# Expert weights in two transfers each, and four result buffers, in a mixture-of-experts backbone

### What does this kernel compute?

```python
def expert_block(args):
    t_blk, e = args
    xb = xt[t_blk]                                  # rows of the tokens routed to expert e
    g_, u_ = jnp.split(xb @ w_gu[e], 2, axis=-1)    # w_gu[e]: 1024 x 1024 (gate and up, 512 each)
    return (jax.nn.silu(g_) * u_) @ w_dn[e]         # w_dn[e]: 512 x 1024
...
y = y.reshape(cap, -1) * gate_buf[:, None].astype(y.dtype)
return jax.ops.segment_sum(y, tok_buf, num_segments=n_tok)
```

### What does the change do?

Every gate-and-up load becomes two transfers of 2 MB, the first for rows k 0 to 3 of each partition and the second for rows 4 to 7; a partition's run in DRAM goes from 32 KB to 16 KB. Each half has its own semaphore. TensorE waits for the first half ahead of k = 0 and for the second ahead of k = 4. The result buffers `yb` go from two to four, so that the copy of block t waits for the store of block t-4; GpSimd still issues a store only when the one before has landed. The small writes of the table to DRAM by which `yst` starts go from two to four.

```diff
-    gu_loaded = [sem(f"gu_loaded{s}") for s in range(3)]
+    gu_loaded = [[sem(f"gu_loaded{s}_{half}") for half in range(2)] for s in range(3)]
...
-    def load_gate_up(eng, layer, e, s, ks=GATE_UP):
+    def load_gate_up(eng, layer, e, s, halves=(LOW, HIGH)):
         src = e_w_gu[layer].rearrange("e (p k) n -> p e k n", p=P)
-        eng.dma_start(gu_w[s][:, ks, :].unsqueeze(1), src[:, bass.ds(e, 1), ks, :]).then_inc(gu_loaded[s], 16)
+        for half in halves:
+            ks = slice(half * KT // 2, (half + 1) * KT // 2)
+            eng.dma_start(gu_w[s][:, ks, :].unsqueeze(1), src[:, bass.ds(e, 1), ks, :]).then_inc(gu_loaded[s][half], 16)
...
-        a0 = PLACE["x"]
+        a0, YB = PLACE["x"], 4
...
-        yb = region(a0 + 1024, 2 * 256)
+        yb = region(a0 + 1024, YB * 256)
...
-                for row in range(2):
+                for row in range(YB):
                     pool.dma_start(tabd[row:row + 1, :], tab[0:1, :]).then_inc(yst, 16)
...
-                    pool.wait_ge(yst, (t + 2) * 16)
-                    pool.dma_start(quarters(ys, t), yb[:, bass.ds((t % 2) * 256, 256)]).then_inc(yst, 16)
+                    pool.wait_ge(yst, (t + YB) * 16)
+                    pool.dma_start(quarters(ys, t), yb[:, bass.ds((t % YB) * 256, 256)]).then_inc(yst, 16)
...
-                    pe.wait_ge(gu_loaded[s], gate_up_landed(layer, s, i))
                     for k in range(KT):
+                        if k % (KT // 2) == 0:
+                            pe.wait_ge(gu_loaded[s][2 * k // KT], (i + layer * N_OF[s] + 1) * 16)
...
                     act.wait_ge(yst, (t + 1) * 16)
-                    act.activation(yb[:, bass.ds((t % 2) * 256, 256)], bank[3][:, 0:256], ACT.Copy).then_inc(yc, 1)
+                    act.activation(yb[:, bass.ds((t % YB) * 256, 256)], bank[3][:, 0:256], ACT.Copy).then_inc(yc, 1)
```

More of the change, by code:

```diff
@@ L194, in hybrid_backbone @@
     ys = nc.dram_tensor("ys", (YROWS, D), F32, kind="Internal").ap()
-    tabd = nc.dram_tensor("tabd", (2, 2 * NE + 1), I32, kind="Internal").ap()
+    tabd = nc.dram_tensor("tabd", (4, 2 * NE + 1), I32, kind="Internal").ap()
     G = S2[:, :, 0:D]
@@ L1142, in hybrid_backbone @@
     N_OF = [len(range(s, NE, 3)) for s in range(3)]
[L1145 to L1152, removed]
-    def load_gate_up(eng, layer, e, s, ks=GATE_UP):
+    LOW, HIGH = 0, 1
+    def load_gate_up(eng, layer, e, s, halves=(LOW, HIGH)):
         src = e_w_gu[layer].rearrange("e (p k) n -> p e k n", p=P)
-        eng.dma_start(gu_w[s][:, ks, :].unsqueeze(1), src[:, bass.ds(e, 1), ks, :]).then_inc(gu_loaded[s], 16)
+        for half in halves:
+            ks = slice(half * KT // 2, (half + 1) * KT // 2)
+            eng.dma_start(gu_w[s][:, ks, :].unsqueeze(1), src[:, bass.ds(e, 1), ks, :]).then_inc(gu_loaded[s][half], 16)
     def load_down(eng, layer, e, s):
@@ L1164, in experts @@
         nt = len(tiles)
-        a0 = PLACE["x"]
+        a0, YB = PLACE["x"], 4
         xg, xT = region(a0, 256), region(a0 + 256, 256)
         sg, av, aT = (region(a0 + 512 + i * P, P) for i in range(3))
-        yb = region(a0 + 1024, 2 * 256)
-        both = region(a0 + 1536, 2, nt * B)
-        pick = region(a0 + 2048, nt, B)
+        yb = region(a0 + 1024, YB * 256)
+        both = region(a0 + 1024 + YB * 256, 2, nt * B)
+        pick = region(a0 + 1280 + YB * 256, nt, B)
         key = slot_key[:, :, 0:nt]
@@ L1210, in _ @@
                     pool.wait_ge(yc, t + 2)
-                    pool.wait_ge(yst, (t + 2) * 16)
-                    pool.dma_start(quarters(ys, t), yb[:, bass.ds((t % 2) * 256, 256)]).then_inc(yst, 16)
-                pool.wait_ge(yst, (n + 2) * 16)
+                    pool.wait_ge(yst, (t + YB) * 16)
+                    pool.dma_start(quarters(ys, t), yb[:, bass.ds((t % YB) * 256, 256)]).then_inc(yst, 16)
+                pool.wait_ge(yst, (n + YB) * 16)
             @block.tensor
@@ L1316, in _ @@
                     act.wait_ge(yst, (t + 1) * 16)
-                    act.activation(yb[:, bass.ds((t % 2) * 256, 256)], bank[3][:, 0:256], ACT.Copy).then_inc(yc, 1)
-                act.wait_ge(yst, (n + 2) * 16)
+                    act.activation(yb[:, bass.ds((t % YB) * 256, 256)], bank[3][:, 0:256], ACT.Copy).then_inc(yc, 1)
+                act.wait_ge(yst, (n + YB) * 16)
                 act.activation(sg[:, 0:1], eps[:], ACT.Copy).then_inc(yc, 1)
@@ L1721, in under_output0 @@
         load_gate_up(sp, 0, 0, 0)
-        load_gate_up(sp, 0, 1, 1, HIGH)
+        load_gate_up(sp, 0, 1, 1, [HIGH])
         load_down(sp, 0, 1, 1)
@@ L1726, in under_norm0 @@
         load_down(sp, 0, 0, 0)
-        load_gate_up(sp, 0, 1, 1, LOW)
+        load_gate_up(sp, 0, 1, 1, [LOW])
     def under_route0(sp):
@@ L1741, in under_norm1 @@
         load_down(sp, 1, 1, 1)
-        load_gate_up(sp, 1, 2, 2, LOW)
+        load_gate_up(sp, 1, 2, 2, [LOW])
     def under_route1(sp):
-        load_gate_up(sp, 1, 2, 2, HIGH)
+        load_gate_up(sp, 1, 2, 2, [HIGH])
         load_down(sp, 1, 2, 2)
```

### What did one profiled run look like?

The page is one execution under the profiler, slowest core; times in us unless marked ns, Lnnn a source line. Parts: engine busy times, 40 slices in busy tenths (PEclk is TensorE's granted clock), DMA queues, the critical chain, the costliest instruction groups (busy, mean ns, idle before and its releaser), DMA issues. The chain is left out here.

```text
span 1827.5 us, 33887 instructions
## 1 busy us (share of the span) xinstructions
PE 1324.5 (72%) x13500; PEld 843.2 (46%) x13501; DVE 608.0 (33%) x1528; ACT 402.1 (22%) x755; POOL 108.1 (6%) x132
## 2 busy tenths in 40 slices
PE   4899998796866666598977498976685655565554
PEld 2577876574433333354544376745442332333232
DVE  1778418744210111111111877088410100010002
ACT  2311114412211111122212413153121111111111
POOL 1000000000000000000002004100000000000001
PEclk8899999897988889899989699998797877777776
DMA  9575216315899999998862644352479999999992
GB/s 360 191 281 189 98 54 259 124 64 231 347 417 422 419 419 420 375 374 318 333 276 65 247 164 140 137 230 95 185 321 420 419 419 423 417 422 418 421 399 83
DMA packets 108311, 520.72 MB, mean 285 GB/s; under 512 B 16693, under 2 KB 17070, under 8 KB 99806
## 3 DMA queue, kind: packets, MB, share of 16 engines
q1 hardware_dynamic: 94338, 502.77, 68.5%
q0 software_dynamic: 13712, 17.11, 2.9%
q10 hardware_dynamic: 204, 0.07, 0.0%
HBM read 499.74 MB, written 20.06 MB: 284 GB/s over the span
## 5 line engine op out<-in xcount | busy, mean ns | idle before, releaser
L1239 PE MATMUL bank<-arena 128*32 128x256 f32 x5184 | 347.3, 427 | 119.2 <-DMA arena<-in_e_w_gu_dram 102.4
L1239 PEld LDWEIGHTS bank<-arena 128*32 128x32 f32 x5184 | 186.1, 124 | 280.0 <-DMA arena<-in_e_w_gu_dram 112.0
L1293 DVE TENSOR_TENSOR arena<-arena,bank 128x128 f32<-128x128 f32 x81 | 23.4, 288 | 776.0 <-ACT arena L1312 776.0
L249 PE MATMUL bank<-place_r 128*128 128x512 f32 x512 | 206.8, 404 | 15.0 <-DVE place_r L244 10.7
L250 PE MATMUL bank<-place_r 128*128 128x512 f32 x512 | 202.6, 396 | 0.0
L251 PE MATMUL bank<-place_r 128*128 128x512 f32 x512 | 202.0, 395 | 0.0
L1251 PE MATMUL bank<-arena 128*32 128x256 f32 x2592 | 199.2, 459 | 3.1 <-issue 2.3
L1317 ACT ACTIVATE arena<-bank 128x256 f32 x81 | 31.0, 383 | 614.3 <-DMA ys<-arena 539.4
L1244 PE MATMUL bank<-ident,arena 128*128 128x128 f32 x81 | 30.6, 377 | 171.4 <-DVE arena L1293 171.4
L1222 PE MATMUL bank<-S,arena 128*32 128x256 f32 x2096 | 131.0, 385 | 11.0 <-DVE arena L1278 11.0
L1251 PEld LDWEIGHTS bank<-arena 128*32 128x32 f32 x2592 | 92.2, 129 | 83.6 <-issue 52.7
(11 more groups left out here) (259 smaller groups left out, 1251.0 us busy)
## 6 DMA issues: line engine op xcount, KB each, us to landing
arena<-in_e_w_gu_dram SPq DMA_DIRECT2D x62, 4096.0 KB, 20.4
arena<-in_e_w_dn_dram SPq DMA_DIRECT2D x64, 2048.0 KB, 18.2
arena<-in_ada_w_dram SPq DMA_DIRECT2D x24, 2048.0 KB, 7.9
arena<-in_m_w_in_dram SPq DMA_DIRECT2D x8, 2048.0 KB, 8.5
arena<-in_d_w_in_dram SPq DMA_DIRECT2D x6, 2048.0 KB, 8.2
ys<-arena POOLq DMA_DIRECT2D x81, 128.0 KB, 14.3
ys<-S SPq DMA_DIRECT2D x1, 8192.0 KB, 33.6
arena<-in_e_w_gu_dram SPq DMA_DIRECT2D x4, 2048.0 KB, 12.5
```

Source lines behind the costliest of these rows:

```text
L249: pe.matmul(to, lh, rl, start=start, stop=False)
L1239: last = pe.matmul(bank[1][32 * q:32 * q + 32, 0:256], lhs, w[:, :, q * P:(q + 1) * P], start=(k == 0), stop=(k == KT - 1), skip_group_che ...
```

### What were the times without the change?

| what | before |
|---|---|
| time, median of 3 runs | 1827.14 us (1824.98 to 1830.38) |
| the profiled execution | 1829.21 us, span 1827.5 us |
| TensorE busy | 1324.5 us (72%) |
| DMA moved | 520.72 MB, mean 285 GB/s |
| gate-and-up transfers, 4096 KB | 62, 20.4 us from issue to landing |
| gate-and-up transfers, 2048 KB | 4, 12.5 us |
| down transfers, 2048 KB | 64, 18.2 us |
| stores of a block's result, 128 KB | 81, 14.3 us |

### Did it help?

The edit saved 2.7% of the run time.

The changed kernel takes 1778.49 us (median, 1777.93 to 1778.70) against 1828.76 us before (1824.98 to 1831.15): a ratio of 0.9727, 95% interval 0.9708 to 0.9745. Medians are over all executions; ratios leave out those over 1.5% above the fastest of their kernel, which are two of four with the split into lower and upper partitions and one of nine with even and odd ones (2528.5 us).

The account below looks back on a forecast made before the run. The prediction took both expert stages as bound by full DMA engines at about 420 GB/s, 15.0 us an expert, with stores a second chain of almost the same period. Sum: 1827 - 13 - 17 = 1797 us, range 1779 to 1814 us.

Parts of the forecast that it names:

- TensorE runs blocks behind the weights: Both expert stages: with two result buffers ScalarE waits for stores (319.6 us in layer 1), and TensorE with it (130.5 us).
- Layer 1, forecast 13 us: End of layer 1's experts: last down product about 5 us after the weights instead of some 20; 13 us counted.
- a backlog of stores: End of layer 1's experts: stores still to land, 5.0 us each, give back some of the gain.
- the 17 us for layer 0: Layer 0's later experts, several blocks each: the lag delays refills and idles DMA; 17 us counted, TensorE being partly nearly full.
- about 30 us of idle transfer: Layer 0, DMA slices from 731 to 914 us: short of 420 GB/s by about 30 us in all.
- Quicker stores: Result stores beside the weights: small packets alternate with 16 KB runs, landing in about 10 us, keeping four buffers from filling.
- The way to the other side: Gate-and-up loads: shorter runs move weights 6% slower, costing 38 us and ending at 1835 us; slower given 0.04.

### Why the gain was there, and why it was larger than forecast

**The main cause is the length of the runs.** The stores of the blocks' results share the DMA engines with the weights. With gate and up loaded in runs of 32 KB for each partition a store landed in 14.3 us, 9.9 of them between its first and its last packet; with runs of 16 KB it landed in 7.6, with 3.8 between the two. With the transfers halved and still only two result buffers the kernel took 1782.2 us, against 1829.3 before and 1778.5 with the whole change; with four buffers alone it took 1811.2. What decides is a pair of kernels that both have two result buffers, two transfers of 2 MB for each load and TensorE waiting for both ahead of its first product. With runs of 16 KB the kernel took 0.978 of the time before (1787.6 us) and stores landed in 7.3 us; with runs of 32 KB, over even and odd partitions, it took 0.997 (1823.0 us) and stores 14.2 us. So it is neither the number nor the size of the transfers.

**That TensorE runs blocks behind the weights because ScalarE's copy waits for stores was right.** ScalarE's waits for stores fell from 539.4 us to 52.5.

**Layer 1, forecast 13 us, gave 13.9.** The forecast had the last down product 20 us after the last weights before and 5 us after them with the change. From the landing of the last weights it was 17.4 us and is 2.0. Both parts of the change shorten the stage from 472.1 us: four buffers alone to 459.0, halves with two buffers to 459.8, both together to 458.2. The forecast gave this to the four buffers, with some of it given back to a backlog of stores. With the buffers alone most of it is given back, 10.2 us behind the stage; with the whole change the part behind it takes as long as before (26.3 us, 26.7 before).

**The step that failed is the 17 us for layer 0, which gave 40.8.** The forecast found about 30 us of idle transfer in the slices up to 914 us and took almost half off, as TensorE seemed nearly full there; and it had no term for the blocks that are left when the last weights of layer 0 are in. Layer 0, in us, up to the landing of the last weights and from there:

| kernel | first gate-and-up product to last weights | last weights to last down product |
|---|---|---|
| before | 495.4 | 43.4 |
| four buffers alone | 491.3 | 33.6 |
| two transfers, runs of 32 KB, two buffers | 489.7 | 43.1 |
| two transfers, runs of 16 KB, two buffers | 473.7 | 33.2 |
| the whole change | 466.0 | 32.0 |

- The idle transfer came back whole, 29.4 us for the 30 counted, and nothing had to come off. From 760 to 940 us TensorE was busy for 154.3 of 180 us with 2478 matmuls, 62.3 ns each; with the change it took 60.0 ns for one, from 760 to 880 us. So there were 25.7 us of idle time and 5.6 us that the low clock cost, taken at these 60.0 ns: 31 us of room. Four buffers alone brought back 4.1 of the 29.4 us; the shorter runs with two buffers 21.7.
- The missing term is 11.4 us: the work left after the last weights went from 43.4 to 32.0 us. About 490 matmuls were left there instead of 670. The lag that the forecast paid out at the end of layer 1 was there at the end of layer 0 too.
- The low clock was part of what looked full. Over layer 0's experts the mean granted clock went from 0.89 to 0.95 and the busy time of the same 6157 matmuls fell by 18 us, as the two rows below show (before, after). Before, six of the 48 blocks had a down product of 3.14 to 3.64 us, all from 742 us on; the others took 1.93, as all do after (1.2 and 2.4 GHz).

```profile
448.88:987.67 538.79, 414.97 (x6157) 223.07 (x6157) 79.84 (x282) 106.92 (x186) 31.81 (x46) 0.89 0.86 350
```

```profile
445.59:943.61 498.02, 396.64 (x6157) 217.14 (x6157) 79.75 (x282) 107.45 (x186) 31.12 (x45) 0.95 0.92 379
```

**Quicker stores, forecast at about 10 us each as a help to the four buffers, were the cause, and took 7.6.** The order was the wrong way round: the forecast priced the buffers, and the runs did most of it. The 7.6 us are the median of the kernel. From 700 to 900 us, where most of the gain of layer 0 arises, the median after is 10.3 us, which is the forecast's figure; before, the stores from 700 to 760 us took 14.2 to 15.0. In layer 1 it is shorter because a store that isn't late falls more often into the time when the down weights pass in packets of 4 KB: 67% of the weights' time beside a store's packets, against 27% before. Runs of 8 KB, against expectation, left the median landing at 7.2 us: 3.9 us pass ahead of a store's first packet whatever the runs, and an unhindered store needs 2.4 us for its packets.

**The way to the other side, slower weights through shorter runs, did not come.** They move at 418 to 421 GB/s with runs of 16 KB. Runs of 8 KB cost about 1% (415 to 416).

**Given back:** 7.6 us between the layers, of which 3.8 are stores that still have to land after the last product; the rest isn't explained.

What the early start on the first half brings stays below what could be measured: with both waits ahead of the first product, two buffers, the kernel took 1787.6 us (ratio 0.978, 0.973 to 0.982) against 1782.2 (0.976, 0.973 to 0.980), and its two expert stages together 0.5 us more.

### What carries over to other kernels?

When a small transfer on the path runs beside a stream of large ones, look at its time from issue to landing under load and without, stretch by stretch: 14.3 against about 4 us here says that it waits on the DMA side, and shorter runs in the stream (here 16 KB for 32 KB, at no cost in GB/s) shortened it, while more buffers behind it only hid part of it. More buffers helped where blocks came no faster than stores landed, left a backlog to be stored at the end, and helped less where blocks came faster. Before a stretch is called full on TensorE, add up its idle time and what a low granted clock costs in it, and ask what work is left when the stage's last transfer is in.

### What did the runs show of the hardware that was not expected?

- With each load as a transfer into partitions 0 to 63 and one into 64 to 127, one after the other, the DMA engines moved 235 GB/s (the down weights, into all partitions, included); with the same bytes by even and odd partitions 421. The packets of 32 KB took 2.53 us instead of 1.23. The Trainium skill, "SBUF — State Buffer", section "Door 1: The DMA port swizzle", says that the speed of a DMA depends on how many of SBUF's 16 ports its partitions reach, and that bit 6 of the partition's number picks one of two; partitions 0 to 63 then reach half of them, and this agrees with the 235.
- A run of 32 KB is one packet in the trace and takes 1.23 us; beside such packets the 144 packets of a store of another queue take 9.9 us, beside packets of 16 KB 3.8 to 4.9, beside none 2.4. That each packet of the store waits for one of the stream is an estimate from these figures.
- Beside a full stream of weights a store's first packet comes 3.9 us after its issue, whether the runs are 32, 16 or 8 KB, and without the stream 1.3 us after.
- Where the weights run at 32 KB, a store that is late stays late: in layer 1 one followed the other every 15 to 16 us, mostly beside the gate-and-up packets (73% of the weights' time beside a store's packets, where over the whole stretch it is 66%).
